# Hybrid attention and mixture-of-experts step: a weight split and two gate loads moved to the end of the attention stage, the overflow slots filled earlier and from constants

### Which function is being tuned?

```python
sa, ca, ga, sf, cf, gf = _modulation(c[:, None, :], w_ada[l], b_ada[l])
q, k, v, bg, cg, u = _project(xs * (1 + ca) + sa, w_in[l])
att = _latent_attention(q, k, v, cache_k[:, l], cache_v[:, l], rpb[l])
mix = _merge(att, _short_conv(bg, cg, u, conv_w[l]), w_out[l])
xs = _layer_norm(ALPHA * xs + ga * mix, ln1_g[l], ln1_b[l])
xs = _layer_norm(ALPHA * xs + gf * _hier_moe(xs * (1 + cf) + sf, *moe_params),
                 ln2_g[l], ln2_b[l])
```

### What does the change do?

1. The low part of the first half of the last output chunk (`split_lo(NW - 1, (0,))`) is made at the last attention step, `v == NV - 1`, instead of `v == 2`; that of the second half stays at `v == 3`. TensorE waits for the first one only ahead of the matmuls that read it.
2. `gate_a` lies in the half of `raw` that is free only after that, so its two loads (512 KB each) move: that of the prompt tokens to just after the split, that of the latent tokens behind `lin_b[1]`.
3. The overflow slots are filled from a 128 x 512 piece of the constants, repeated, instead of from `g1`, and right behind the bias windows of head pair 0 instead of pair 1. The bytes are the same.

```diff
-            sp.wait_ge(s_wlo, E0)
+            sp.wait_ge(s_wlo, E0 - 1)
             sp.wait_ge(s_clo, 4)
             sp.wait_ge(s_mrd, 16)
-            mod_vector(gate_a[:, 1, :], 0, 1)
             mod_vector(lin_a[:, 1, :], 2, 1)
             sp.dma_start(ln1_g, dap(ins["ln1_g"], 0, [[0, P], [1, D]])).then_inc(s_vec[1], 16)
             sp.dma_start(ln1_b, dap(ins["ln1_b"], 0, [[0, P], [1, D]])).then_inc(s_vec[1], 16)
-            mod_vector(gate_a[:, 0, :], 0, 0)
             mod_vector(lin_a[:, 0, :], 2, 0)
+            sp.wait_ge(s_wlo, E0)
+            mod_vector(gate_a[:, 1, :], 0, 1)
...
             mod_vector(lin_b[1], 1, 1)
+            mod_vector(gate_a[:, 0, :], 0, 0)
             mod_vector(lin_b[0], 1, 0)
...
                 load_bias(g, 0, 3)
-                if g == 1:
-
+                if g == 0:
+
+                    pool.wait_ge(s_const, 16)
                     for j in range(2):
                         r0 = (NE + j * MORE // 2) * CAP
-                        pool.dma_start(y_dram[r0:r0 + MORE // 2 * CAP, :].rearrange("(p a) d -> p (a d)", p=P),
-                                       g1[:, :]).then_inc(s_yz, 16)
+                        pool.dma_start(y_dram[r0:r0 + MORE // 2 * CAP, :].rearrange("(p a) (h c) -> p (a h) c", p=P, c=CH),
+                                       const[:, 0:CH].unsqueeze(1).to_broadcast([P, MORE * D // (2 * CH), CH])).then_inc(s_yz, 16)
...
-                if v in (2, 3):
-                    split_lo(NW - 1, (v - 2,))
+                if v == 3:
+                    split_lo(NW - 1, (1,))
+                if v == NV - 1:
+                    split_lo(NW - 1, (0,))
...
                     pe.wait_ge(s_p, 2 * (NV - 1))
                     pe.wait_ge(s_clo, 4)
-                    pe.wait_ge(s_wlo, E0)
+                    pe.wait_ge(s_wlo, E0 - 1)
                     conv_part(0, range(4, 8))
...
                 for c in range(2):
+                    if n == 0 and c == 1:
+                        pe.wait_ge(s_wlo, E0)
...
             pe.wait_ge(s_clo, 4)
-            pe.wait_ge(s_wlo, E0)
             pe.wait_ge(s_wrl, 32)
```

### Where does the old version spend its time?

One profiled execution on the slowest core, in us unless ns is written; L12 is line 12 of the kernel. 1 busy time (PEld: TensorE's weight loads), 2 busy tenths in 40 slices (PEclk: granted clock), 3 DMA queues, 4 the chain that ended last, 5 costly groups with the idle time before them and its releaser, 6 DMA issues.

```text
span 602.9 us, 8098 instructions
## 1 busy us (share of the span) xinstructions
PE 539.9 (90%) x3225; PEld 441.5 (73%) x3226; DVE 361.5 (60%) x577; ACT 273.4 (45%) x380; POOL 91.7 (15%) x121
## 2 busy tenths in 40 slices
PE   3798999999989998778999999986999999999672
PEld 0467889988759998556678788965888888787330
DVE  1246131453202040598856998797999998988484
ACT  1336130202113121577760112247888888786273
POOL 0004700000200000122100000021122122300431
PEclk9987999999999999989999999997999999999977
DMA  7986994473933402269609601379999999998568
GB/s 285 396 310 219 282 350 175 141 279 140 288 148 121 175 26 105 62 260 274 153 2 348 211 35 51 142 286 365 336 407 410 421 414 421 406 346 304 183 244 166
DMA packets 54974, 146.01 MB, mean 242 GB/s; under 512 B 7288, under 2 KB 16051, under 8 KB 48792
## 3 DMA queue, kind: packets, MB, share of 16 engines
q1 hardware_dynamic: 41368, 109.46, 50.1%
q0 software_dynamic: 10832, 34.43, 17.3%
q10 hardware_dynamic: 2736, 1.61, 0.9%
HBM read 127.07 MB, written 23.35 MB: 250 GB/s over the span
## 4 chain that ended last, share of the span: by engine, by line
PE 52%; DMA 20%; DVE 12%; issue 8%; ACT 5%; SPq 1%; POOL 0%; DVEq 0%; ACTq 0%; POOLq 0%
DMA uni<-in_w_expert_out 8%; PE PS L1573 7%; PE PS L1575 6%; PE PS L1574 6%; PE PS L1628 6%; PE PS L1629 6%; PE PS L1633 6%; DMA raw<-in_w_ada 5%; PE PS L1590 3%; DMA g<-in_x_prompt 3%; PE PS L1839 2%; DVE act_lo L1335 2%; DMA uni<-h_rows,uni 1%; DMA uni<-bias_windows 1%; PE PS L1896 1%
## 5 line engine op out<-in xcount | busy, mean ns | idle before, releaser
L1573 PE MATMUL PS<-w_hi,act_hi 128*128 128x512 f32 x252 | 102.8, 408 | 4.3 <-DVE act_lo L1340 2.5
L1628 PE MATMUL PS<-act_hi,w_hi 128*128 128x320 f32 x320 | 99.3, 318 | 1.7 <-ACT g L726 1.7
L1575 PE MATMUL PS<-w_hi,act_lo 128*128 128x512 f32 x252 | 99.1, 393 | 0.0
L1574 PE MATMUL PS<-w_lo,act_hi 128*128 128x512 f32 x252 | 98.9, 393 | 0.0
L1629 PE MATMUL PS<-act_lo,w_hi 128*128 128x320 f32 x320 | 97.7, 313 | 0.0
L1329 DVE TENSOR_TENSOR w_lo<-raw,w_hi 128x2048 fp32r<-128x2048 f32 x32 | 73.0, 2286 | 1.8 <-ACT w_hi L872 1.0
L1633 PE MATMUL PS<-act_hi,w_lo 128*128 128x320 f32 x320 | 73.7, 312 | 0.0
L1628 PEld LDWEIGHTS PS<-act_hi,w_hi 128*128 128x128 f32 x320 | 61.3, 192 | 7.9 <-issue 3.4
L872 ACT ACTIVATE w_hi<-raw 128x2048 fp32r<-128x2048 f32 x32 | 61.1, 1913 | 9.7 <-DMA raw<-in_w_expert_in 6.0
L1629 PEld LDWEIGHTS PS<-act_lo,w_hi 128*128 128x128 f32 x320 | 61.2, 191 | 0.0
L1573 PEld LDWEIGHTS PS<-w_hi,act_hi 128*128 128x128 f32 x252 | 47.9, 190 | 16.5 <-issue 5.5
(11 more groups left out here) (244 smaller groups left out, 866.5 us busy)
## 6 DMA issues: line engine op xcount, KB each, us to landing
raw<-in_w_expert_in SPq DMA_DIRECT2D x32, 1024.0 KB, 12.2
raw<-in_w_ada SPq DMA_DIRECT2D x24, 1024.0 KB, 9.5
uni<-in_w_expert_out SPq DMA_DIRECT2D x16, 1024.0 KB, 12.1
raw<-in_w_in SPq DMA_DIRECT2D x12, 1024.0 KB, 9.3
expert_rows<-uni POOLq DMA_DIRECT2D x16, 512.0 KB, 8.0
expert_rows<-g POOLq DMA_DIRECT2D x2, 2560.0 KB, 11.9
g<-in_x_sample SPq DMA_DIRECT2D x2, 2048.0 KB, 14.2
raw<-in_w_out SPq DMA_DIRECT2D x4, 1024.0 KB, 7.5
```

The source lines that it names most:

```text
L1573: T.matmul(out, lh, rh, start=first, stop=False)
L1574: T.matmul(out, lh, rl, start=False, stop=False)
L1575: return T.matmul(out, ll, rh, start=False, stop=last)
L1628: T.matmul(out, a, h_hi[:, k, sl], start=f, stop=False)
```

### How long did it take before?

| | before |
|---|---|
| time, median of 3 runs | 607.17 us (603.1 to 607.61) |
| the profiled execution | 604.92 us, span 602.9 us |
| mean granted TensorE clock | 0.964 |
| PE / VectorE / ScalarE / GpSimd busy | 90% / 60% / 45% / 15% |
| chain that ended last | PE 52%, DMA 20%, VectorE 12%, issue 8%, ScalarE 5% |
| HBM read, written | 127.07 MB, 23.35 MB |
| the fill (`expert_rows<-g`) | 2 issues of 2560 KB, median 11.9 us to landing |

### What happened to the run time?

New time over old: 1.0211, so slower.

The changed kernel takes 618.23 us (median of 4 runs, 616.35 to 620.18) against 605.13 us (4 runs, 603.09 to 607.61): the ratio is 1.0211, with a 95% interval of 1.0173 to 1.0248. It is about 13 us slower. The prediction, 612.5 us, started from 607.2 us, the median of three runs; with the fourth the kernel before stands at 605.13 us.

What follows compares the result with a forecast made beforehand. VectorE was taken to pace attention, and TensorE's wait for the last modulation weights to be exposed to the fill: 607.2 + 8 - 1.5 = 613.7 us, shaded to 612.5, range 604 to 617; chance 0.48 of over 1% slower.

Steps and rivals of the forecast that it cites:

- which transfer would be hit: Last modulation weights, issued at 156.22 us, landing 15.34 us later: fill bytes moving before 171.6 us push their landing back.
- nothing absorbs it: TensorE runs without a gap from the weights' landing to the attention stage, so the 8 us delay stays whole.
- the share of the two queues: From 160 us two queues share evenly: 3.2 MB of fill goes with 3.2 MB of weights, 8 us at 390 GB/s.
- The count of weights: At 160 us some 3.2 MB of the last modulation weights are still to come.
- Taking 1.2 us off the sum: The sum of 613.7 us was shaded to 612.5, since the fill may start late or get less than half.
- The attention part: Attention stage, where VectorE sets the pace: moved subtraction and gate loads together win about 1.5 us.
- the subtraction taken out of VectorE's early chain: Attention stage: removing a 2.29 us subtraction wins only about 0.9 us, as ScalarE rounds the same weights until 258.2 us.
- a wait for a bias window: VectorE's 1.05 us wait at 296.14 us should go once 1 MB of gates no longer moves there.
- cost for the gate loads: End of attention: gates travel beside the last shift vector, whose landing starts the next stage; may cost 0.5 us.
- +8 and -1.5: 8 us lost to fill ahead of the last modulation weights, about 1.5 us won in attention.
- The way to 605.5 us: Fill's queue gets a small share until weights land, then runs on idle engines; only attention gain left; no separate chance.

### Why the loss was foreseen and its size was not

**The main cause.** The fill of 5.24 MB, moved to about 155 us, moves before the last modulation weights are in, for which TensorE waits with nothing else to do. The weights' landing went from 15.34 to 28.39 us after their issue, and 5.24 MB in those 13.05 us is 402 GB/s, close to the 407 to 422 GB/s at which the full engines moved. The fill moved alone made the kernel 2.0% slower (618.71 us), as the whole change did; with the same fill held back until the weights had been multiplied, the kernel took 605.36 us against 605.66 us before; with only half of it ahead, the landing was 6.52 us late and the kernel's median 4.8 us higher (612.27 against 607.51 us).

**Right: which transfer would be hit, and that nothing absorbs it.** The prediction named the wait for these weights, already exposed before, and held that TensorE runs without a gap from there to attention. From the fold of the weights' product (eight small matmuls behind their multiplication) to the first row maximum of the attention stage both kernels take 67.9 us.

**Wrong: the share of the two queues.** The prediction counted 3.2 MB of weights left at 160 us, let both queues move the same number of bytes, and so let 3.2 MB of the fill go first: 8 us. The count of weights was good (SyncE's queue moved 3.13 MB from 160 to 172 us in the kernel before, 3.06 MB from 160 to 184 us in the changed one). The share of equal bytes was the step that failed. The DMA view of the changed kernel shows it from 172 to 176 us (queue: packets, MB, share of 16 engines; q0 is GpSimd's queue, q1 SyncE's):

```profile
q0 software_dynamic: 237, 0.96, 58.4%
q1 hardware_dynamic: 235, 0.46, 29.7%
```

The queues moved as many packets, not as many bytes: 237 of about 4 KB for the fill, 235 of about 2 KB for the weights. Two bytes of fill go with each byte of weights, so 3.2 MB of weights leave room for 6.4 MB, more than the fill has. All 5.24 MB went first, 13 us in place of 8. Taking 1.2 us off the sum, because the fill might get less than half, went the wrong way as well. The Trainium skill, in "DMA: Bandwidth & Descriptors", section "Queues, rings and completion order", states that each DMA engine goes round between the queue rows that have work, a packet at a time; this trace agrees, with 237 and 235 packets here (from 158 us on; from 156 to 158 us the counts were 80 and 238). The same page, section "SWDGE vs HWDGE vs iDMA", gives a packet as "≤4096 B preferably"; the fill's packets were of 4 KB whether it was written in pieces of 2 KB, in pieces of 1 KB, or in half rows that don't adjoin, while from `g1`, in the kernel before, they were of about 20 KB (1.72 MB in 84), beyond that figure; the measurement decides. That it is the size of the packets, and not the queue, that sets the share of bytes can be read at the point where GpSimd's queue passes from the bias windows, with their smaller packets, to the fill. Of the changed kernel, from 160 to 162 us and then from 162 to 164 us:

```profile
q0 software_dynamic: 140, 0.29, 43.2%
q1 hardware_dynamic: 136, 0.27, 37.1%
...
q0 software_dynamic: 139, 0.57, 69.0%
q1 hardware_dynamic: 136, 0.28, 35.9%
```

The counts stay equal; the mean packet of GpSimd's queue doubles from 2.1 to 4.1 KB, and its bytes with it. By these counts packets of 2 KB on both sides would share the bytes equally, as the prediction had it; that is an estimate. No run here gave the fill smaller packets, so what that would do to the kernel's time is not shown.

**Missing: the clock behind the longer wait.** TensorE waited 10.30 us for the first half of the last weights and, after eight matmuls, 4.21 us for the second, as its timeline shows:

```profile
177.92 1.93 PE L1594 MATMUL PS<-raw,uni 128*32 128x512 f32 x8 [10.30 <-DMA raw<-in_w_ada]
184.07 1.93 PE L1594 MATMUL PS<-raw,uni 128*32 128x512 f32 x8 [4.21 <-DMA raw<-in_w_ada]
```

Stretches of the changed kernel, with busy us and count of PE, PEld, DVE, ACT, POOL, then granted clock, DMA share and GB/s:

```profile
172.00:184.00 12.00, 1.93 (x8) 0.23 (x8) 0.00 (x0) 0.00 (x0) 0.00 (x0) 0.50 0.89 358
184.00:188.00 4.00, 3.93 (x13) 1.89 (x14) 0.00 (x0) 0.60 (x1) 0.00 (x0) 0.52 0.02 4
```

A granted clock of 0.50 is the lower level, 1.2 GHz of 2.4 GHz. The eight matmuls behind the landing took 1.93 us against 1.07 us in the profile before, and from the landing to the fold of the product it was 8.52 against 6.81 us: 1.7 us which the prediction left out. It isn't the fill's alone: with only the moved split and gate loads, and waits as short as before (0.97 and 1.47 us, with eight matmuls between them), the clock fell too in the profiled execution, and landing to fold took 8.26 us. The Trainium skill, in "TensorE: Matmul & The Clock Gate", section "Part 1: The HAM clock gate", states that the array runs at 1.2 GHz out of idleness and at 2.4 GHz once it has been kept busy; the stretches above agree, with 0.50 granted while TensorE waits and 1.00 in the next one (188.0 to 192.6 us).

**The attention part: right in kind, too small to see.** The prediction had 1.5 us: 0.9 us of the subtraction taken out of VectorE's early chain, about 1 us of a wait for a bias window, and 0.5 us of cost for the gate loads. VectorE began the fifth attention step 0.97 us earlier after the stage's start, the wait for the bias window is gone (the row that the prediction cites for full DMA engines shows only that wait; the DMA view of the kernel before has them nearly full until about 294 us, 2 us ahead of it), and the stage is 1.2 us shorter in the changed kernel and 1.7 us with the moved split and gate loads alone. The gates cost nothing that shows: the last shift vector lands 5.54 us after its issue, against 5.67 us. In the kernel's time the part alone gives a ratio of 0.9989 (0.9954 to 1.0023), no difference that can be told.

**The sum.** +8 and -1.5 were forecast; with the measured terms it is +13.05 for the landing, +1.7 for the clock, -1.2 for attention, and +0.05 for the rest (0.6 us gained ahead of the weights' issue, 0.65 us lost behind attention, neither traced further): 13.6 us between the profiles, 13.1 us between the medians. The way to 605.5 us that the prediction kept open, that the fill's queue would get only a small share, is the opposite of what happened: it got two thirds of the bytes. What stays open is how much of the loss smaller packets of the fill would have saved, and why the clock falls in some executions and not in others after nearly the same waits.

### What carries over to other kernels?

A transfer that nobody waits for isn't free where it shares the engines with one that somebody waits for. Count its bytes against the full rate (here 402 GB/s), and take as the worst case that all of them go first; before a lower share is assumed, read from the DMA view how many packets and bytes each queue moves while both are busy. One wait that holds such a transfer behind the exposed one took the whole loss away here.

### What was not expected of the hardware?

- GpSimd's queue and SyncE's moved the same number of packets while both were busy: 237 and 235 in 4 us of the changed kernel, 255 and 252 with pieces of 1 KB, 270 and 275 with half rows. That was two bytes to one with packets of 4 and 2 KB, and one to one (0.29 and 0.27 MB, 140 and 136 packets) while GpSimd's packets were still of 2.1 KB in the mean. Just behind the issues, from 156 to 158 us, the counts of the changed kernel were apart, 80 against 238; no run here shows why.
- The fill's packets were of about 4 KB for pieces of 2 KB and of 1 KB, and for half rows that don't adjoin in DRAM. From `g1`, with 20 KB in a row in each partition, the kernel before moved 1.72 MB in 84 packets, about 20 KB each (265 to 269 us).
- After two short waits for the same weights (0.87 and 1.46 us, with eight matmuls between) TensorE went on at the full clock in the profile before (8 matmuls in 1.07 us). After 0.97 and 1.47 us (only split and gate loads moved), and after 1.04 and 1.46 us (fill behind the weights), it went on at half (1.94 us).
